# TensorE forms the first norm's scale modulation, VectorE its shifts, and the modulation's input is spread from a column on chip

## What was changed

The first norm's scale columns leave VectorE. `w_ada` of those columns is laid out a second time as matmul weights (`w_ada_scale`). `scale_product(k)` makes 8 calls with a 128x128 fp32 tile of it stationary and one column of silu(c) moving, and VectorE adds the bias to two tiles' results at a time (`scales`). The shift columns stay ada chunks on VectorE. The order of the stream is scale 0, shift 0, scale 1, shift 1, ... to tile 5, three cut chunks, scale 6, shift 6, scale 7, shift 7. The products of tiles 6 and 7 are made inside `project_wide_first`, ahead of k = 3. `c` comes as 8 columns at the end of `vecs`. ScalarE applies silu to these, TensorE spreads them over the partitions (8 calls with the identity moving) and ScalarE copies the result from PSUM to `c_rows`. The sums of squares stand after scale 1, and the spread of the first norm after scale 2. The `hold` calls of the first spread (4 and 60) are gone. ScalarE's queue loads `consts` ahead of `x`. VectorE and ScalarE work on the three cut chunks at tile 6.

```diff
@@ -148,7 +148,8 @@
-SHARED = {"root_part": "root", "mem_root": "root", "mem_gained": "lru_tanh", "mem_rstd": "rden",
+SHARED = {"root_part": "root", "c_silu": "c_act", "scales": "ada_mod",
+          "mem_root": "root", "mem_gained": "lru_tanh", "mem_rstd": "rden",
@@ -501,7 +502,7 @@
         ADA_STEPS = {0: KF + KD, 1: 18, 2: KF + KD, 3: KF + KD, 4: 18, 5: KF}
-        ADA_FIRST = [seg * KD + k for k in range(KD) for seg in (1, 0)]
+        SCALES = [6, 7, 3, 6]
@@ -512,7 +513,6 @@
-            sp.dma_start(c_rows[:, :], dram["c_rows"]).then_inc(*did("c_in", 0, by=16))
@@ -672,8 +672,6 @@
                     gap_value(n, 4, 10)
-                else:
-                    hold(7, 4)
@@ -683,8 +681,6 @@
                     hold(6, 4)
-                else:
-                    hold(7, 60)
@@ -776,13 +772,28 @@
-            def project_wide_first(items, x, ready, after=()):
+            def scale_product(k):
+                w, used = arrived("w_ada_scale", k)
+                b = SCALES[k // 2]
+                if k % 2 == 0:
+                    refill(b)
+                for j in range(KD):
+                    mn = mm(bank[:, b, k:k + 1], w[:, j * P:(j + 1) * P], vec("c", j), j == 0, j == KD - 1)
+                mn.then_inc(*did("scale_raw", k, also=[used]))
+                readers[b] = [("scales", k // 2)]
+            def project_wide_first(items, x, ready, last=()):
...
                 took = [(*cut(name, i), done, readers_of, b) for name, i, done, readers_of, b in items]
-                ada_take(after)
-                for k in range(KD):
+                held.setdefault("first_cuts", len(order))
+                for k in range(KD):
+                    if k == 3:
+                        for n in last:
+                            scale_product(n)
+                            ada_take([n])
@@ -864,7 +875,8 @@
             def ffn(s, l, which, norm, next_norm):
-                spread(norm)
+                if s:
+                    spread(norm)
@@ -873,7 +885,7 @@
                 project_wide_first(items(0) + items(1)[0:1], xn_hl, ("normed_lower", norm),
-                                   ADA_FIRST[KD + 4:] if s == 0 else ())
+                                   range(KD - 2, KD) if s == 0 else ())
@@ -1178,9 +1190,19 @@
             pe.wait_ge(*of("consts_in", 0))
+            pe.wait_ge(*of("c_silu", 0))
             for k in range(KD):
-                squares_sum(0, k, KD)
-            ada_take(ADA_FIRST[:KD + 4])
+                mn = mm(bank[:, k // 4, (k % 4) * P:(k % 4 + 1) * P], vec("c", k).broadcast_to((P, P)), ident, True, True)
+            mn.then_inc(*did("c_rows_raw", 0))
+            readers[0] = readers[1] = [("c_act", 0)]
+            for k in range(KD - 2):
+                scale_product(k)
+                ada_take([k])
+                if k == 1:
+                    for j in range(KD):
+                        squares_sum(0, j, KD)
+                elif k == 2:
+                    spread(0)
@@ -1646,7 +1668,7 @@
                         half = 0.5 if i // KD % NMOD in (2, 8) else 1.0
-                        if i == ADA_FIRST[0]:
+                        if i == 0:
@@ -1685,6 +1707,13 @@
+            def scales(j):
+                dve.wait_ge(*due("scale_raw", 2 * j + 1))
+                V.tensor_tensor(mods(0, 1, 2 * j, 2), bank[:, SCALES[j], 2 * j:2 * j + 2], vec("b_ada", KD + 2 * j, 2),
+                                ALU.add).then_inc(*did("scales", j))
+                dve.wait_ge(*of("scales", j))
@@ -1693,7 +1722,11 @@
                     if n == 0 and k < KD:
-                        modulated(KD + k, k)
+                        if k == KD - 2:
+                            work_ahead(held["first_cuts"])
+                        if k % 2 == 0:
+                            scales(k // 2)
+                        modulated(k)
@@ -1864,9 +1897,9 @@
             bias_steps()
-            modulated(KD, 0, KD + 1, 1, KD + 2, 2)
+            modulated(0, 1)
             rstd(0)
-            modulated(KD + 3, 3)
+            modulated(2)
@@ -2427,13 +2460,15 @@
                     if k == KD - 2:
-                        starting[0] = False
+                        if n == 0:
+                            work_ahead(held["first_cuts"])
...
             def ffn(s):
+                starting[0] = False
@@ -2590,10 +2625,13 @@
+            act.dma_start(consts[:, :], dram["consts"]).then_inc(*did("consts_in", 0, by=16))
             act.dma_start(X[:, :, :], dram["x"]).then_inc(*did("x_in", 0, by=16))
-            act.dma_start(consts[:, :], dram["consts"]).then_inc(*did("consts_in", 0, by=16))
-            act.wait_ge(*due("c_in", 0))
-            A.activation(c_rows[:, :], c_rows[:, :], ACT.Silu).then_inc(*did("c_act", 0))
+            act.wait_ge(*due("vecs_in", 0))
+            A.activation(vec("c", 0, KD), vec("c", 0, KD), ACT.Silu).then_inc(*did("c_silu", 0))
+            act.wait_ge(*due("c_rows_raw", 0))
+            A.activation(c_rows[:, :].rearrange("p (b c) -> p b c", b=2), bank[:, 0:2, :], ACT.Copy).then_inc(
+                *did("c_act", 0))
@@ -3027,11 +3065,11 @@
-             "b_gn_g_2", "b_gn_b_2"))], 1)
+             "b_gn_g_2", "b_gn_b_2", "c"))], 1)
...
-    d["c_rows"] = np.repeat(a["c"], P, 0)
+    d["w_ada_scale"] = tiles(a["w_ada"][0][:, D:2 * D])
```

More of the change, by code:

```diff
@@ L122 @@
             ("b_in", 2 * KD), ("gate_b", 2 * KD), ("lam", KD), ("b_out", KD), ("mu", 6 * KD),
-            ("w0", KD), ("a0", KD), ("k_k", KD), ("k_a", KD), ("r_k", KD), ("gn_g", KD), ("gn_b", KD)]
+            ("w0", KD), ("a0", KD), ("k_k", KD), ("k_a", KD), ("r_k", KD), ("gn_g", KD), ("gn_b", KD), ("c", KD)]
 VEC_AT, VEC_W = packed(VEC_COLS)
```

## What the kernel has to compute

```python
c_act = jax.nn.silu(c)
for l in range(DEPTH):
    mod = c_act @ w_ada[l] + b_ada[l]
    sh1, sc1, g1, sh2, sc2, g2, sh3, sc3, g3 = jnp.split(mod, N_MOD, axis=-1)
    x = x + 0.5 * g1[:, None, :] * swiglu(modulate(x, sh1, sc1), ffn1_gate[l], ffn1_up[l], ffn1_down[l])
    ...

def modulate(x, shift, scale):
    return rms_norm(x) * (1 + scale[:, None, :]) + shift[:, None, :]
```

## Baseline

| what | us |
|---|---|
| median of 3 executions | 2227.57 (2227.35 to 2227.81) |
| the profiled execution, its own time | 2232.29 |
| span of the profiled execution, first to last instruction | 2230.5 |
| TensorE busy in the span | 2148.6 (96%) |
| VectorE busy | 1525.0 (68%) |
| ScalarE busy | 1185.9 (53%) |
| weights read from memory in the span | 418.81 MB, 189 GB/s |

### Its profile

The page is one execution under the profiler, slowest core; times in us unless marked ns, Lnnn a source line. Parts: engine busy times, 40 slices in busy tenths (PEclk is TensorE's granted clock), DMA queues, the critical chain, the costliest instruction groups (busy, mean ns, idle before and its releaser), DMA issues.

```text
span 2230.5 us, 40877 instructions
## 1 busy us (share of the span) xinstructions
PE 2148.6 (96%) x16808; PEld 1943.7 (87%) x16808; DVE 1525.0 (68%) x2122; ACT 1185.9 (53%) x2084; POOL 376.1 (17%) x360
## 2 busy tenths in 40 slices
PE   7999999899999999999999999999989988999998
PEld 7888989888888889888888999888878977898887
DVE  6897767688779867676775785476547644546753
ACT  4564556565555535675655565465436532455542
POOL 0131022111102110221111002110231540033001
PEclk9999999999999999999999999999998999999999
DMA  7987762467768867525665545355533400434552
GB/s 277 355 307 268 258 246 96 163 244 264 246 243 283 292 241 273 193 86 180 213 226 199 183 167 180 105 188 180 189 121 114 143 12 3 133 128 152 189 188 96
DMA packets 116824, 425.13 MB, mean 191 GB/s; under 512 B 12960, under 2 KB 14752, under 8 KB 115744
## 3 DMA queue, kind: packets, MB, share of 16 engines
q1 hardware_dynamic: 113184, 410.34, 52.8%
q10 hardware_dynamic: 3456, 12.18, 1.5%
HBM read 418.81 MB, written 3.67 MB: 189 GB/s over the span
## 4 chain that ended last, share of the span: by engine, by line
PE 83%; DVE 6%; issue 4%; ACT 3%; DMA 2%; POOL 1%; SPq 0%; POOLq 0%; DVEq 0%; ACTq 0%
PE banks L581 82%; DVE weight_lower L1643 1%; POOL heap L2907 1%; PE banks L1094 1%; ACT weight_upper L2356 1%; DMA weight_ring<-ffn_gate_dram 1%; DMA weight_ring<-w_ada_dram 1%; DVE weight_ring L1654 1%; PE banks L1463 0%; ACT xn_t L2530 0%; ACT heap L2563 0%; DMA weight_ring<-b_w_rkv_dram 0%; DVE silu L1844 0%; DVE xn_t L1850 0%; DVE heap L2125 0%
## 5 line engine op out<-in xcount | busy, mean ns | idle before, releaser
L1643 DVE TENSOR_TENSOR weight_lower<-weight_ring,weight_upper 128x1024 fp32r<-128x1024 f32 x580 | 744.7, 1290 | 309.3 <-ACT weight_upper L2356 308.2
L581 PE MATMUL banks<-xn_halves,weight_upper 128*128 128x512 f32 (+1 forms) x3680 | 814.6, 343 | 5.6 <-ACT weight_upper L2356 2.8
L2356 ACT ACTIVATE weight_upper<-weight_ring 128x1024 fp32r<-128x1024 f32 x580 | 608.1, 1054 | 340.1 <-PE banks L581 187.4
L581 PEld LDWEIGHTS banks<-xn_halves,weight_upper 128*128 128x128 f32 x3680 | 622.4, 191 | 68.6 <-issue 3.7
L581 PE MATMUL banks<-xn_halves,weight_lower 128*128 128x256 f32 x2832 | 528.5, 285 | 4.2 <-DVE xn_halves L1676 2.1
L581 PEld LDWEIGHTS banks<-xn_halves,weight_lower 128*128 128x128 f32 x2832 | 440.1, 192 | 29.3 <-DVE xn_halves L1676 3.2
L581 PE MATMUL banks<-hidden,weight_upper 128*128 128x512 f32 x1216 | 308.8, 393 | 0.6 <-DVE heap L2092 0.6
L2907 POOL TENSOR_TENSOR heap<-heap 128x256 f32<-128x256 f32 x120 | 121.3, 1015 | 897.3 <-ACT heap L2639 595.9
L581 PEld LDWEIGHTS banks<-hidden,weight_upper 128*128 128x128 f32 x1216 | 216.9, 189 | 37.7 <-DVE heap L2092 0.7
L1654 DVE CUSTOM_DVE_ANT_0 weight_ring<-weight_ring,c_rows,vecs 128x1024 f32<-128x1024 f32 x144 | 187.4, 1305 | 33.5 <-DMA weight_ring<-w_ada_dram 32.8
L581 PEld LDWEIGHTS banks<-hidden,weight_lower 128*128 128x128 f32 x1216 | 169.1, 190 | 14.1
(11 more groups left out here) (305 smaller groups left out, 2443.1 us busy)
## 6 DMA issues: line engine op xcount, KB each, us to landing
weight_ring<-w_ada_dram SPq DMA_DIRECT2D x144, 512.0 KB, 4.6
weight_ring<-ffn_gate_dram SPq DMA_DIRECT2D x88, 512.0 KB, 4.3
weight_ring<-ffn_up_dram SPq DMA_DIRECT2D x88, 512.0 KB, 4.7
weight_ring<-ffn_down_dram SPq DMA_DIRECT2D x88, 512.0 KB, 3.4
weight_ring<-m_w_up_dram SPq DMA_DIRECT2D x64, 512.0 KB, 3.2
weight_ring<-m_w_down_dram SPq DMA_DIRECT2D x64, 512.0 KB, 3.3
weight_ring<-w_in_dram SPq DMA_DIRECT2D x58, 512.0 KB, 4.4
weight_ring<-b_w_rkv_dram SPq DMA_DIRECT2D x24, 512.0 KB, 3.3
```

What stands on the lines that cost most here:

```text
L581: return nc.tensor.matmul(o, w, r, start=first, stop=last)
L1643: V.tensor_tensor(w_lo[:, n % RING, :], ring[:, n % RING, :], w_hi[:, j % SPLITS, :].bitcast(F32), ALU.subtract).then_inc(*did("weight_low ...
L2356: A.activation(w_hi[:, j % SPLITS, :], ring[:, n % RING, :], ACT.Copy).then_inc(*did("weight_upper", j))
```

## Expected

TensorE, busy for 2148.6 of 2230.5 us, was taken as the bound, carrying early delays to the end. Nine serial steps moved the first slots' release from 46.95 to 66.7 us: 2227.57 + 19.75 = 2247.3 us, range 2240 to 2254.

## Timing with the edit

Change in run time: +0.78%.

The changed kernel takes 2243.88 us (median of four, 2241.98 to 2246.54) where the kernel before takes 2227.46 us: the ratio is 1.0078, its interval 1.0061 to 1.0095, so 14 to 21 us more. Forecast were 2247.3 us, with 2240 to 2254 as the range. The profiled execution has a span of 2243.9 us, 13.4 more than before.

The account below looks back on a forecast made before the run.

Parts of the forecast that it names:

- T: Time when tile 7 of the first three projections is done and three slots come free: 46.95 us before, forecast 66.7.
- Step 1: Kernel start: vecs, first in SyncE's queue, lands at 5.8 us and silu of 8 columns is done at 6.1 us.
- Step 3: TensorE's products of tiles 0 to 5, sums of squares and norm's spread at the low clock: together 28.8 us.
- low end: At the spread of c: it might raise the clock for one stretch of 3.4 us, saving about 3.1 us.
- the reading of the earlier trace rows: TensorE's one-column streams: they run at 0.218 us in a low clock, don't raise it, and let a high clock fall.
- Step 9: Tiles 5 to 7 of the first three projections, after a broken stretch: 4.2 us, ending at T.
- Steps 4 to 8: From the wait for products 4, 5 through cuts, tiles 0 to 2, products 6, 7 to tile 5: 38.5 to 62.5 us.
- The first: Rival at the start: products at the high clock throughout, 0.115 us; T 51.0, 4.1 us later, 2231.6 us; chance 0.10.
- The second: Rival at the start: VectorE's passes stay the bound, 8 of 16 gone; T 36.6, time 2217 us; chance 0.05.
- The third: Rival behind T: clock stays low into the layer, everything at its dear end; +27, 2254.6 us; chance 0.04.

Follow-up runs that it names:

- the wide products: Changed kernel with 128 equal moving columns in place of one in the products and first sums of squares: 2230.73 us, ratio 1.0031 to the kernel before.
- the longer-hold run: Changed kernel with 35 identity calls behind product 5, in place of 26, reaching to the first projection: ratio 1.0084 to the kernel before.
- the reordered kernel without holds: Changed kernel with 128-column products and first sums, products 6 and 7 behind product 5, their chunks ahead of the cuts, no identity calls: 2223.15 us, ratio 0.9995.
- products at an eighth: Changed kernel with one call of eight made for each product, scale columns incomplete: 2231.05 us, ratio 1.0031; run again, ratio 1.0038.
- the reordered kernel: Changed kernel with 128-column products and first sums, products 6 and 7 behind product 5, their chunks ahead of the cuts, 24 identity calls: 2216.83 us, ratio 0.9965.

## Afterwards

### Why the prediction was right, and where its terms were off

The direction, the mechanism and the range held; the sum was 4.5 us too long at T (66.7 against 62.2), by three terms, steps 1, 3 and 9. Step by step, in us:

| step | forecast | measured |
|---|---|---|
| 1 input there, silu done | 6.1 | 4.6 |
| 2 spread of c | 3.6 | 3.5 |
| 3 products 0 to 5, sums, spread | 28.8 | 26.6 |
| 4 VectorE's tiles 4 and 5, ScalarE's | 5.15 | 5.0 |
| 5 three cut chunks | 4.8 | 4.9 |
| 6 tiles 0 to 2 | 5.1 | 5.3 |
| 7 products 6 and 7 | 4.4 | 4.2 |
| 8 second wait to tile 5 | 4.5 | 4.7 |
| 9 tiles 5 to 7 | 4.2 | 3.5 |

**Step 1 was mis-sized**, by 1.5 us, and lay outside its own bounds of 4.9 to 6.8 us for the landing. The lower bound was taken from a lone 512 KB chunk in the middle of the run; 297 KB at the head of the queue took 3.5 us from issue:

```profile
vecs<-vecs_dram SPq DMA_DIRECT2D x1, 297.0 KB, 3.5
consts<-consts_dram ACTq DMA_DIRECT2D x1, 161.5 KB, 3.7
```

A chunk of another size, landing at another time, is no bound. Scaling its 4.2 us by the bytes would have missed too, on the other side: 2.4 us.

**Step 3 was mis-sized** by 2.2 us. Behind the spread of c the clock was 1.00 for one stretch, which the sum had only as a low end (3.1 us). Product 0 took 1.86 us and product 1 2.73, 2.4 us less than two at the low clock; the wait of 0.6 us for chunk 2 goes against it. The rest is the price of an instruction, 0.213 us (10.24 / 48) where 0.218 was taken from a single row's duration with its last instruction's tail. During the stream of single columns the clock then fell, and it stayed at 0.50 for 23 us of full business: the reading of the earlier trace rows held, and the wide products showed that the clock was the cause. In the longer-hold run that early stretch was absent, so it isn't to be counted on.

The Trainium skill (TensorE: Matmul & The Clock Gate, Part 1) has activity release the throttle. By the profile's busy time it doesn't here: 23.00 of 23.00 us, 0.50. The same skill's warning (Trainium Kernel Development and Optimization, Performance Expectations) that matmul busy time is a bad metric for how close a kernel is to roofline agrees with this stretch, in which each instruction moves one column. The weight loads were as busy, 22.99 us, so here neither busy share shows the halved clock.

**Step 9** came out 0.7 us shorter, as the clock rose inside tile 5. **Steps 4 to 8** each came within 0.2 us. The two causes of the loss were shown apart: the clock by the wide products (T less 10.7), the place of products 6 and 7 by moving them (T less 6.9). Together that makes 17.6 us, and the reordered kernel without holds, which has both, had T at 44.51, 17.7 less than the changed one (its last two shift passes stay behind the cuts, which is a small difference). So nothing of size is left to explain at T: with both mended, what is left of the change is a gain of 2.4 us there.

**The rivals.** The first, products at the high clock, priced T at 51.0; the kernel that makes it true had 51.49. That it is so near is partly luck: its first projection started 1.0 us before the rival's 34.9, and took 1.5 us longer to T than the rival's 16.1, as the clock fell again inside tile 5. The second, VectorE's passes as the bound with a T of 36.6, didn't come even with products at an eighth. There its condition was met only in part, as products 6 and 7 stayed in their place; where neither wait is left, in the reordered kernel, T was 42.05. The third, a low clock behind T, wasn't seen: 1.00 from 62.2 to 76.4 us.

**One step said too much.** Step 3 had the removed holds give the high clock, "and that is gone". In the kernel before that clock had fallen again by the first projection, 0.50 from 37.4 us, and putting 26 calls back moved T by 0.1 us. Their removal cost little here, at most the 1.4 us that the longer holds gave behind the start of the projection. The clock that was missing was that of the products themselves.

### What to carry to other kernels

Work moved to an idle TensorE costs by the clock that it gets there: a stream of one-column products may be busy without a gap and run at half speed, and more columns can then be faster. Ask of each moved piece who waits for it and what stands behind that waiter, since the wait for products 6 and 7, with half of the tiles behind it, used up what the passes spared had given. Filling idle time gave 2.5 us at T where what follows runs through; ahead of a stage that is broken by waits no gain showed at T, and at most 1.4 us inside the stage.

### What was not expected of the hardware

A 128x1 and a 128x128 fp32 product have the same price at the high clock, 0.115 us an instruction and 5.82 / 48 = 0.121 in the wide kernel; at the low clock 0.213 to 0.218 and 0.225. So one moving column or 128 make hardly a difference. That the weight load, which both have, sets the price is likely (it was busy for 22.99 of 23.00 us) but was not shown apart. And whole executions of one kernel, timed one after another, scatter over 10 us, 2220.18 to 2230.5 us for the kernel before, while T repeats to 0.3 us in the profiles of one kernel, so that the first 70 us say more about such a change than the total.
